# A two-layer hybrid decoder on eight cores: x by two queues, and mixer weights stored by the second tile

## What was changed

It does five things. (1) The first tile's x comes by two queues, even pieces by SyncE and odd pieces by ScalarE, ahead of the parameters. (2) x, its copy between the layers and y lie in DRAM piece by piece, [tile, 8, 128, 544], where a partition's pieces lay beside each other before. (3) The small matrices are one float32 tensor, brought by SyncE into a part of MIX and cast by one ScalarE instruction; GpSimd's two casting transfers are gone. (4) Layer 1's 20 input and 8 output units are stored by tile 1, where tile 0 stored them; so tile 1 loads them in float32, where it loaded the bf16 copies. Layer 2's stay with its first tile. (5) The order of the steps is written out as one table per engine; apart from the new step `mat` the order on TensorE, as far as iterations 0 and 1 were read, is that of before.

```diff
 def wants_store(g, kind, i, *piece):
     t = g % NTILE
     if kind in ("in", "out"):
-        return t == 0
+        return t == (1 if g < NTILE else 0)
...
-    xT = din("xT", [128, NTILE, 8, W])
+    xT = din("xT", [NTILE, 8, 128, W])
-    pwbd_d = din("pwbd", [128, 2, 2, 128])
-    ident_d = din("ident", [128, 2, 128])
+    mat_d = din("mat", [128, 6, 128])
...
-    x1_d = nc.dram_tensor("x1", [128, NTILE, 8, W], F32).ap()
+    x1_d = nc.dram_tensor("x1", [NTILE, 8, 128, W], F32).ap()
...
+        PWB = MAT[:, 0:4, :].rearrange("p (a b) n -> p a b n", a=2)
+        IDB, OBB = MAT[:, 4, :], MAT[:, 5, :]
+        MATF = MIX[:].rearrange("p k n -> p (k n)").bitcast(F32)[:, 0:768].rearrange("p (a n) -> p a n", n=128)
...
         def gpsimd(pool):
-            pool.dma(PWB[:], pwbd_d).then_inc(pw_in, "pw")
-            pool.dma(IDOB[:], ident_d).then_inc(id_in, "id")
...
+            def mat(g):
+                act.wait_ge(mat_in, "mat")
+                act.act(MAT[:], MATF, AF.Copy).then_inc(act_done, "mat")
...
             act.load(LN_EXP)
+            for k in range(1, 8, 2):
+                act.dma(XB[0][:, k], xT[0, k]).then_inc(x_in[0][k], ("x", 0))
             act.wait_ge(par_in, "par")
...
-                sp.dma(XB[g % 2][:, k], src[:, g % NTILE, k, :]).then_inc(x_in[g % 2][k], ("x", g))
+                sp.dma(XB[g % 2][:, k], src[g % NTILE, k]).then_inc(x_in[g % 2][k], ("x", g))
...
+            for k in range(0, 8, 2):
+                load_x(0, k)
             sp.dma(PAR[:], par_d).then_inc(par_in, "par")
-            for k in range(8):
-                load_x(0, k)
             sp.dma(CST[:], cst_d).then_inc(cst_in, "cst")
+            sp.dma(MATF, mat_d).then_inc(mat_in, "mat")
             load_states(0)
```

More of the change, by code:

```diff
@@ L2 @@
 from contextlib import ExitStack
-from itertools import zip_longest
 import concourse.bass as bass
@@ L164, in of @@
         return self.where[group]
-FIRST = {
[5 rows of a table removed]
-    ),
-    "ACT": (
[5 rows of a table removed]
-    ),
-    "DVE": (
[5 rows of a table removed]
-    ),
-}
-EARLY = ("ac", "au", "ab", "ab2", "dg", "da")
[L190 to L219, removed]
+EARLY = ("ac", "au", "ab", "ab2", "dg", "da")
 def ffn_steps(g):
@@ L231, in ffn_steps @@
     return st
[L234 to L241, removed]
-    "PE": (
[L243 to L251, removed]
+ORDER = {
[33 rows of a table added]
         "",
@@ L254 @@
     "ACT": (
[L255 to L263, removed]
[40 rows of a table added]
         "",
@@ L266 @@
     "DVE": (
[L267 to L275, removed]
[36 rows of a table added]
         "",
@@ L278 @@
 }
-def places(engine, i):
-    return [int(n, 36) for n in PLACES[engine][i]]
 def schedule(engine):
     order = []
[L289 to L296, removed]
+    for i, words in enumerate(ORDER[engine]):
+        ffn = iter(ffn_steps(i - 1) if 1 <= i <= 2 * NTILE else ())
+        for word in words.split():
+            if word.isdigit():
+                order += [next(ffn) for _ in range(int(word))]
+            else:
+                name, at = word.split(":")
+                order.append((name,) + tuple(int(n) for n in at.split(".")))
+        order += ffn
     return order
@@ L396, in build_program @@
     cst_d = din("cst", [128, NCST])
-    pwbd_d = din("pwbd", [128, 2, 2, 128])
-    ident_d = din("ident", [128, 2, 128])
-    yT = dout("yT", [128, NTILE, 8, W])
+    mat_d = din("mat", [128, 6, 128])
+    yT = dout("yT", [NTILE, 8, 128, W])
     conv_pT = dout("conv_pT", [128, 2, 2, 2])
@@ L433, in build_program @@
         PAR = sb("PAR", [128, NPAR], F32)
-        PWB = sb("PWB", [128, 2, 2, 128], BF16)
-        IDOB = sb("IDOB", [128, 2, 128], BF16)
+        MAT = sb("MAT", [128, 6, 128], BF16)
         ONEB = sb("ONEB", [128, 128], BF16)
@@ L462, in build_program @@
         PF = es.enter_context(nc.psum_tensor("pf", [128, 2048], F32))
-        IDB, OBB = IDOB[:, 0, :], IDOB[:, 1, :]
+        PWB = MAT[:, 0:4, :].rearrange("p (a b) n -> p a b n", a=2)
+        IDB, OBB = MAT[:, 4, :], MAT[:, 5, :]
+        MATF = MIX[:].rearrange("p k n -> p (k n)").bitcast(F32)[:, 0:768].rearrange("p (a n) -> p a n", n=128)
         def carve(buf, off, shape, dt, size=8 * W):
@@ L536, in build_program @@
         w_in_slot = [Tally("w_in_slot%d" % i, 16) for i in range(NSLOT)]
-        cst_in, par_in, pw_in, id_in = [Tally(n_, 16) for n_ in ("cst_in", "par_in", "pw_in", "id_in")]
+        cst_in, par_in, mat_in = [Tally(n_, 16) for n_ in ("cst_in", "par_in", "mat_in")]
         x_in = [[Tally("x_in%d_%d" % (b_, k), 16) for k in range(8)] for b_ in range(2)]
@@ L549, in build_program @@
         outs = x_out + [y_out] + hs_out + [cpa_out, cpb_out, cpd_out, csa_out, csb_out, csd_out, hp_out]
-        tallies = [pe_done, act_done, dve_done] + w_in_slot + [cst_in, par_in, pw_in, id_in, sa_in, sb_in, sd_in]
+        tallies = [pe_done, act_done, dve_done] + w_in_slot + [cst_in, par_in, mat_in, sa_in, sb_in, sd_in]
         tallies += [t for b_ in x_in for t in b_] + sh_in + udx_in + wb_out + outs
@@ L661, in bw @@
                 f = mbank.take(pe, ("Bw", g, c), 2, 2, act_done, ("mixB", g, c))
-                pe.wait_ge(pw_in, "pw")
+                pe.wait_ge(act_done, "mat")
                 pe.wait_ge(dve_done, ("pl", g, c))
@@ L711, in ca @@
                 f = mbank.take(pe, ("TK", g, ch), 3, 1, act_done, ("ktok", g, ch)).bitcast(BF16)
-                pe.wait_ge(id_in, "id")
+                pe.wait_ge(act_done, "mat")
                 for p in range(2):
@@ L1069, in end_stats @@
                     act.wait_ge(dve_done, ("x4", g, 4, 1))
-                    act.dma(yT[:, g % NTILE, 4:6, cols], FF[:, 4:6, cols]).then_inc(y_out)
-            steps = {"sq": sq, "stats": stats, "ac": ac, "bp": bp, "bw": bw, "dg": dg, "cv": cv, "zb": zb, "ln1": ln1, "ln2": ln2,
+                    act.dma(yT[g % NTILE, 4:6, :, cols].rearrange("k p n -> p k n"), FF[:, 4:6, cols]).then_inc(y_out)
+            steps = {"mat": mat, "sq": sq, "stats": stats, "ac": ac, "bp": bp, "bw": bw, "dg": dg, "cv": cv, "zb": zb, "ln1": ln1, "ln2": ln2,
                      "e": down_half, "t4": end_stats,
@@ L1151, in ab2 @@
                 f = spare(g, "ab").of(("Ab", g, c))
+                if g == 0:
+                    dve.wait_ge(act_done, "mat")
                 dve.wait_ge(pe_done, ("Ab", g, c))
@@ L1481, in load_x @@
                     sp.wait_ge(x_out[k], ("x", g - NTILE))
-                sp.dma(XB[g % 2][:, k], src[:, g % NTILE, k, :]).then_inc(x_in[g % 2][k], ("x", g))
+                sp.dma(XB[g % 2][:, k], src[g % NTILE, k]).then_inc(x_in[g % 2][k], ("x", g))
             def store_x(g, k):
                 dst = x1_d if g < NTILE else yT
-                sp.dma(dst[:, g % NTILE, k, :], FF[:, k]).then_inc(x_out[k], ("x", g))
+                sp.dma(dst[g % NTILE, k], FF[:, k]).then_inc(x_out[k], ("x", g))
             def spread_ud(g, c):
@@ L1515, in sync @@
                             sp.wait_ge(dve_done, ("x4", LAST, k, a))
-                            sp.dma(yT[:, LAST % NTILE, k:k + n, cols], FF[:, k:k + n, cols]).then_inc(x_out[k])
+                            sp.dma(yT[LAST % NTILE, k:k + n, :, cols].rearrange("k p n -> p k n"), FF[:, k:k + n, cols]).then_inc(x_out[k])
                 elif i >= 2:
@@ L1647 @@
             pwbd[hh * 64:(hh + 1) * 64, l, c, hh * 64:(hh + 1) * 64] = pw[l, g]
+    mat = np.ascontiguousarray(np.concatenate([pwbd.reshape(128, 4, 128), ident], axis=1))
     def units(w, nu):
@@ L1666 @@
         tok = np.concatenate([xp[:, 0], xs, xp[:, 1]], axis=1)
-        xT = np.ascontiguousarray(tok.reshape(NTILE, W, 8, 128).transpose(3, 0, 2, 1))
+        xT = np.ascontiguousarray(tok.reshape(NTILE, W, 8, 128).transpose(0, 2, 3, 1))
         def st(a, R):
@@ L1675 @@
             "w_in_u": w_in_u, "w_out_u": w_out_u, "w_gate_u": w_gate_u, "w_up_u": w_up_u, "w_down_u": w_down_u,
-            "par": par, "cst": cst, "pwbd": pwbd, "ident": ident,
+            "par": par, "cst": cst, "mat": mat,
         })
@@ L1694 @@
         r = R[b]
-        tok = np.asarray(r["yT"]).transpose(1, 3, 2, 0).reshape(NTILE, W, 1024)
+        tok = np.asarray(r["yT"]).transpose(0, 3, 1, 2).reshape(NTILE, W, 1024)
         y_prompt[b] = np.concatenate([tok[:, 0:256], tok[:, 288:544]], axis=1).reshape(2048, 1024)
```

## The computation

```python
for l in range(DEPTH):
    h = rmsnorm(x, norm_mix_pre[l])
    (a_b, a_c, a_u, b_p, c_q, c_f, c_i, c_g, d_a, d_g) = jnp.split(h @ w_in[l], N_BLOCKS, axis=-1)
    ya = a_b * causal_dwconv(a_c * a_u, s_conv[:, l], conv_w[l])        # width 3
    yb = grouped_matmul(multiscale_pool(b_p), pool_w[l]) * pool_scale[l]
    yc, st = hgrn2(c_q, c_f, c_i, c_g, lower[l], s_hgrn[:, l], hgrn_norm[l])
    yd = silu(layernorm(causal_dwconv(d_a * sigmoid(d_g)) + conf_b[l])) # width 31
    mix = jnp.concatenate([ya, yb, yc, yd], axis=-1) @ w_out[l]
    x = x + rmsnorm(mix, norm_mix_post[l])
    h = rmsnorm(x, norm_ffn_pre[l])
    ff = (silu(h @ w_gate[l]) * (h @ w_up[l])) @ w_down[l]
    x = x + rmsnorm(ff, norm_ffn_post[l])
```

## The kernel as it stood

| | before |
|---|---|
| time, median of 3 runs | 1647.59 us |
| profiled execution: time, span of its slowest core | 1648.41 us, 1646.8 us |
| TensorE busy | 1575.8 us (96%) |
| VectorE busy | 836.3 us (51%) |
| ScalarE busy | 739.8 us (45%) |
| GpSimd's DMA queue | 247.39 MB, 62.9% of the 16 engines |
| SyncE's and ScalarE's DMA queue (q1) | 52.37 MB, 10.5% |
| weight stores (wb<-WR), in the costliest DMA group | 158 of 256 KB |

### One profiled run, no edit

The page is one execution under the profiler, slowest core; times in us unless marked ns, Lnnn a source line. Parts: engine busy times, 40 slices in busy tenths (PEclk is TensorE's granted clock), DMA queues, the critical chain, the costliest instruction groups (busy, mean ns, idle before and its releaser), DMA issues.

```text
span 1646.8 us, 37919 instructions; the slowest of 8 cores (1640.9 to 1646.8 us)
## 1 busy us (share of the span) xinstructions
PE 1575.8 (96%) x14064; PEld 1284.6 (78%) x14064; DVE 836.3 (51%) x1784; ACT 739.8 (45%) x1179; POOL 518.6 (31%) x969
## 2 busy tenths in 40 slices
PE   5768999999999999999999999999999999999997
PEld 2546787888778887888878888788887888788886
DVE  4767642346544565354763546625654456535312
ACT  4454534442655335643356335554255443564113
POOL 2312344223234332233423233122333422222221
PEclk9979999999999999999999999999999999999999
DMA  9865999876779878558957698677588984544644
GB/s 208 202 163 130 192 204 215 144 230 179 169 159 217 256 183 199 155 163 228 244 165 180 198 223 202 118 125 236 162 187 203 215 257 141 159 127 143 188 129 143
DMA packets 128259, 302.42 MB, mean 184 GB/s; under 512 B 23424, under 2 KB 38912, under 8 KB 127792
## 3 DMA queue, kind: packets, MB, share of 16 engines
q0 software_dynamic: 90912, 247.39, 62.9%
q1 hardware_dynamic: 36896, 52.37, 10.5%
q10 hardware_dynamic: 272, 0.23, 0.0%
HBM read 290.02 MB, written 70.97 MB: 219 GB/s over the span
## 4 chain that ended last, share of the span: by engine, by line
PE 80%; DMA 7%; DVE 5%; SPq 3%; issue 2%; ACT 2%; DVEq 0%; ACTq 0%; POOL 0%; POOLq 0%
PE pf L106 51%; PE pm L106 29%; SPq L142 3%; DMA XB<-x 1%; DMA XB<-xT 1%; DVE FFR L115 1%; DMA UDX<-FFR 1%; DMA WR<-w_up_u 1%; DVE NTMP L123 1%; DMA wb<-WR 1%; DMA WR<-w_gate_u 1%; DVE MR L115 0%; DVE ACTB L115 0%; ACT KTOK L112 0%; PE pm L109 0%
## 5 line engine op out<-in xcount | busy, mean ns | idle before, releaser
L106 PE MATMUL pf<-HF,WR 128*128 128x272 bf16 x5632 | 676.3, 279 | 3.7 <-DMA WR<-w_up_u 1.4
L106 PEld LDWEIGHTS pf<-HF,WR 128*128 128x128 bf16 x5632 | 546.2, 98 | 111.6 <-issue 11.7
L142 POOL DMA_DIRECT2D WR<-wb x533 | 286.2, 539 | 697.7 <-PE pf L106 381.0
L106 PE MATMUL pf<-ACTB,WR 128*128 128x272 bf16 (+1 forms) x2728 | 320.4, 278 | 0.6 <-issue 0.2
L106 PEld LDWEIGHTS pf<-ACTB,WR 128*128 128x128 bf16 x2728 | 265.7, 98 | 48.7 <-issue 1.5
L112 ACT ACTIVATE TMPF<-pf 128x544 f32<-128x544 f32 x176 | 109.6, 623 | 337.9 <-PE pf L106 299.1
L115 DVE TENSOR_TENSOR ACTB<-pf,TMPF 128x544 bf16<-128x544 f32 x176 | 127.0, 721 | 254.3 <-PE pf L106 196.7
L106 PE MATMUL pm<-H,WR 128*128 128x272 bf16 x1920 | 235.6, 281 | 5.1 <-DVE H L123 2.7
L106 PEld LDWEIGHTS pm<-H,WR 128*128 128x128 bf16 x1920 | 188.0, 98 | 44.7 <-issue 9.7
L112 ACT ACTIVATE MR<-pm 128x544 f32<-128x544 f32 (+4 forms) x178 | 92.0, 526 | 211.3 <-PE pm L106 209.3
L94 ACT ACT_TABLE_LOAD x112 | 143.7, 1283 | 3.1 <-PEq L377 1.1
(11 more groups left out here) (150 smaller groups left out, 1389.7 us busy)
## 6 DMA issues: line engine op xcount, KB each, us to landing
WR<-wb POOLq DMA_DIRECT2D x500, 256.0 KB, 3.9
wb<-WR POOLq DMA_DIRECT2D x158, 256.0 KB, 7.4
WR<-w_down_u POOLq DMA_DIRECT2D x64, 256.0 KB, 6.3
WR<-w_gate_u POOLq DMA_DIRECT2D x43, 256.0 KB, 7.1
WR<-w_up_u POOLq DMA_DIRECT2D x43, 256.0 KB, 7.1
WR<-w_in_u POOLq DMA_DIRECT2D x40, 256.0 KB, 9.4
XB<-xT SPq DMA_DIRECT2D x32, 272.0 KB, 10.0
x<-FFR SPq DMA_DIRECT2D x32, 272.0 KB, 10.9
```

The costliest lines, as they stand in the source:

```text
L106: return Ins(self.h and self.h.matmul(out, lhsT=lhsT, rhs=rhs, start=start, stop=stop))
L142: return Ins(self.h and self.h.dma_start(out=out, in_=in_))
```

## On the chip

The edit cost 0.51% of the run time.

The changed kernel takes 1655.61 us where the kernel before takes 1647.63 us (medians); the ratio is 1.0051, with a 95% interval of 1.0039 to 1.0064: slower by about half a per cent. The profiled executions took 1653.26 us after and 1648.41 us before, with spans of 1651.4 and 1646.8 us on core 2. The ratios here leave disturbed executions out, the medians do not.

A forecast was written before the change was run, and what follows sets the result against it. The prediction took TensorE to bound the kernel, sharing that role with the DMA engines in the two stretches changed. It summed 1647.6 - 8 + 7 = 1646.6 us, no change, with a range of 1635 to 1658 us.

The forecast's parts named there:

- the first term: First tile's mixer: 8 us gained, as some 20 stores (19 us of DMA work) leave and x comes by two queues.
- The second term: Second tile: 7 us lost as stall, out of 13 us of DMA work added by eight input units.
- the eight output units into the down-projection with some room: Second tile's down-projection: the output units' stores and float32 loads find some room there; no loss counted.
- the eight late input units: Second tile, 160 to 280 us, DMA share 1.0: units f, q, v, g add 13 us of DMA work, 7 us stall.
- the twelve early ones: Second tile, 100 to 160 us, DMA share 0.22, 0.67 and 0.43: twelve input units are taken nearly free.
- the wait for x: First tile's mixer, chain through the eight pieces of x: perhaps 2.5 us gained.
- the waits for an input weight and for UDX: First tile's mixer: 3 of 4.39 us gained on the input weight, 3 of 6.86 us on the spread UDX copies.
- the new layout of x moves nothing on the path: Layout of x in DRAM: claimed to move nothing on the path.
- layer 2 is not touched: Layer 2's mixer weights: keeps its store rule, no term in the sum.
- the way named to the slower side: DMA-bound second tile's mixer: all 13 and some 3 us come through, first tile gives 5; 1658 us; slower 0.35.

## Looking back

### Why the prediction was wrong

The prediction was no change, 1646.6 us: 8 us gained in the first tile against 7 us lost in the second. The kernel became 8.0 us slower, by 0.51%. On the mean of the cores the first tile gained 3.1 us and the stretch behind it, from its end to a fixed piece of 82 matmuls at some 415 us (the second stretch below), lost 8.4 us. So most of the miss in the number is the first term, 4.9 us too large. The second term was near its 7 us, but the loss came from other weights than the prediction had named.

**The main cause: the eight output units of layer 1's mixer, moved out of the first tile into a full stretch of the second.** When only these eight are stored by the second tile in place of the first, the kernel takes 1652.75 us against 1645.3 us, ratio 1.0048; when only the twenty input units are, the ratio is 0.9999. The whole rule alone gives 1.0050, and the changed kernel with the old rule 1.001. TensorE uses the second tile's output units from 276 to 301 us in the kernel before (core 2), right behind the last gate and up units, each of which was a float32 load and mostly a store. Before, eight bf16 copies came at this point, and behind them the DMA engines caught up: their share fell from 1.04 (240 to 280 us) to 0.88 (280 to 320 us) with TensorE always busy. In the changed kernel they are eight float32 loads and eight stores, the share stays at 1.03 and TensorE is busy for 35.6 of those 40 us, waiting for w_out_u (2.3 us) and w_down_u (2.0 us). It makes 299 matmuls there where it made 348, which is 5.6 us at 0.115 us each.

**The step that failed: "the eight output units into the down-projection with some room".** There was no such room, and the trace of the kernel before said so. The DMA share, the last column but one, is 0.96 from 280 to 300 us, and behind that:

```profile
300.00:320.00 20.00, 20.00 (x175) 16.91 (x173) 11.46 (x16) 13.09 (x23) 5.11 (x10) 1.00 0.80 120
```

From 280 to 320 us that leaves 20 x 0.04 + 20 x 0.20 = 4.8 us of free DMA time, and five of the eight output units are loaded even before, at a share of 1.04. Eight units at 0.67 + 0.93 us, an estimate from the windows of before, bring 12.8 us. The difference, 8.0 us, is near what the kernel with only the output units moved lost in its second stretch: 268.7 us against 261.3 to 262.4 for kernels with the old rule. The down-projection has room only behind 320 us (share 0.79), too late for weights that are used by 301.

**The other half of that step: 7 us of stall for the eight late input units from 160 to 280 us.** With all twenty input units alone moved, the second stretch takes 263.0 us, 0.6 to 1.7 us more, and the first tile is done some 2.4 us earlier than with the outputs alone; the time does not move. The same count fits it. In the kernel before, the DMA share is 0.22 from 100 to 120 us, and then:

```profile
120.00:140.00 20.00, 18.87 (x162) 15.48 (x159) 7.75 (x18) 8.89 (x15) 5.36 (x10) 1.00 0.67 176
140.00:160.00 20.00, 16.01 (x114) 12.13 (x115) 18.70 (x41) 8.36 (x12) 4.81 (x9) 0.83 0.43 78
160.00:180.00 20.00, 19.66 (x171) 16.40 (x169) 14.30 (x36) 11.04 (x16) 7.50 (x14) 1.00 0.97 255
180.00:200.00 20.00, 18.89 (x197) 14.40 (x198) 15.92 (x38) 12.84 (x23) 7.54 (x15) 1.00 0.87 150
```

These windows leave 20 x (0.78 + 0.33 + 0.57 + 0.03 + 0.13) = 36.8 us free, and all twenty input units bring 20 x 1.6 = 32 us, so by this count the work is done before the full stretch begins. I had counted room for the twelve early ones only and set the other eight against the share from 200 us on. So it was luck that the sum's second term, 7 us, came near the measured 8.4: its place was wrong.

Both counts were made after the result, and the price of a unit in them is only an estimate. In the whole execution it does not show: GpSimd's DMA queue took 62.3% of the span with twenty more float32 loads and 62.9% before, and the cores of one kernel differ by more than the 13 us in question (61.3% to 63.9% with the outputs only).

**The first term, 8 us gained in the first tile, was too large: 3.1 us.** Its parts were 2.5 us of the wait for x and 3 us each of the waits for an input weight and for UDX. The start came later instead: the first H came at 21.7 us on the mean of the cores for 20.5, because ScalarE needs the parameters before its first square and they now stand behind four pieces of x: they landed 11.92 us after their issue, not 2.8. I had listed this reordering and not asked who waits for the parameters. With them ahead of x and nothing else changed, the first H came at 16.9 us and the first tile was done at 143.5 us for 148.9. So a tile without stores and with x by two queues can give 8.5 us against the kernel before (152.0), about the 8 us of the prediction; the place of the parameters took most of it. Even so the kernel was not faster: 1649.78 us, ratio 1.0032 (0.9997 to 1.0067). On core 2 the waits for an input weight (4.39 us) and for UDX (6.86 us) became 5.31 and 5.95 us.

With the parameters ahead, ScalarE ended its eighth square at 14.4 us (core 4), before the change at 17.3 us (core 2), so x came sooner. The issue time was there to save: the eighth piece was issued at 6.65 us from one queue, while from two SyncE had issued its four by 3.5 us. No run separates this from the new layout of x and the two transfers that are gone. The Trainium skill, "DMA: Bandwidth & Descriptors", section "Rules for kernel authors", says that spreading transfers over SyncE and ScalarE adds no bandwidth, as all share the same 16 engines, and saves only issue time. By these figures the trace agrees.

The parameters landed 11.92 us after their issue behind four pieces and 2.8 us after it ahead of them. The Trainium skill, "DMA: Bandwidth & Descriptors", section "Queues, rings and completion order", says that on each DMA engine the descriptors of a queue are consumed in ring order. The trace agrees with it.

**Loads or stores?** In the kernel whose second tile only loaded all 28 units in float32, the second stretch grew by 1.7 to 2.8 us; with the stores too, by 7.4 to 8.6 us. Both are part of it and the stores are the larger, 5.8 us; by the DMA time that I gave them (0.93 us a store, 0.67 us more a load) they would be 1.4 times the loads, and they were 2.1 to 3.4 times. A store may cost by another way too: GpSimd, which issues all weight transfers in order, refills a slot of the ring only when the store out of it has landed. From 240 to 320 us it waited 13.7 us for such landings with the outputs only (core 6), 7.9 us before and 8.5 us in the changed kernel (core 2), and 7.0 us with the inputs only (core 0). No run separates these waits from the DMA time itself. With the stores put into the third tile that tile lost 6.5 us, and the kernel was as slow as the change (ratio 1.0059).

**What held.** That the new layout of x moves nothing on the path: with the old store rule the new start and layout together cost at most 0.2%. That layer 2 is not touched: from the piece of 64 matmuls in the fourth iteration to the end, the mean core takes 1068.9 us before and 1067.7 after. That the second tile's mixer could be short of DMA time, which was the way named to the slower side (1658 us).

**Open.** The timed medians lie 8.0 us apart, and the mean core of the pair of profiles lost 4.0 us. The kernel's time is its slowest core. With the new store rule alone, the mean core of the timed executions went from 1640.4 to 1646.6 us and the slowest from 1643.2 to 1651.2, so some 6 of the 8 us fall on the mean core and 2 are a wider spread; what widens it is not known. It was also not tried whether the output units alone suffer more from their loads or their stores, nor the input units' new rule together with the parameters first.

### What to carry to other kernels

When a transfer can be made by either of two tiles, count the free DMA time in the windows up to where its data is used, not over the stage. By a count made after the result, twenty units brought 32 us of work to 36.8 us of room and cost nothing, and eight brought 12.8 us to at most 4.8 us and cost everything; it is an estimate that fits two cases, not a tested rule. Cheap transfers behind a run of dear ones were a recovery here, and making them dear moved the stall onto what came next. And when a queue is reordered, ask for each transfer in it which engine waits for it first: 176 KB of parameters behind four pieces of x, in place of ahead of them, cost 4.8 us at the first H and 5.4 us at the end of the first tile. In the kernel's time their gain was not clear of noise.

### What the runs showed of the hardware that was not expected

- This small transfer's landing depended on its place in the queue: PAR, 176 KB, landed in 2.8 us ahead of x and in 11.9 us behind four 272 KB pieces, with four more on ScalarE's queue.
- The first tile handed a start that came 4.8 us earlier on in full (5.4 us at its end, means of the cores), though its gaps were read as belonging to ScalarE and VectorE.
- The two halves of a move do not share its cost by their number: 20 of the 28 units cost nothing (ratio 0.9999) and 8 cost the whole 0.5% (1.0048).
- Waits for weights cost more than TensorE's idle time tells: from 280 to 320 us it was idle for 4.4 us in the changed kernel (core 2, granted clock 1.00), and made 49 matmuls fewer than the 348 of before, 5.6 us at 0.115 us each.
